# Conformer convolution with banded matrices over eight token phases and 16 features, exchanged through HBM; prefix transposes ahead of their strip; old rows copied whole

## The edit

The convolution's matrices change. The product u is written in eight token phases (token mod 8) per channel row, goes to a scratch tensor in HBM, and comes back with partitions made of 8 phases and 16 channels, one group of 16 channels at a time (eight reads a block). On this layout five banded 128 x 128 matrices per group, each with one tap per pair of phases, give the whole convolution: 8 groups x 5 matmuls of 209 columns (129 token columns, 16 x 5 for the decode sequences). POOL builds the bands in two halves a block, from taps that the host has laid out and SP loads. ACT evicts the result in 16 pieces a block, it goes to a second scratch tensor, and eight reads bring it back with channels on partitions, phases apart; the layer norm reads it so and puts tokens in order. Each half of a convolution stands between the matmul groups of the next block. POOL asks for a block's two weights at once; there are four weight slots.

In the prefix, transposes of two chunks stand ahead of a strip's matmuls and their sums behind it, in two PSUM banks by turns; the last ten chunks go with the first five x strips, whose order changes. The old rows go out whole (30 of 30), behind the Conformer work, and the host cuts the four. Column tiles of the z, output and MLP stages change (344, 344, 402), and `x1` lies in two areas.

```diff
-CT = [(0, 374), (374, 373), (747, 373)]
-YT = [(0, 364), (364, 363), (727, 363)]
+CT = [(0, 376), (376, 376), (752, 368)]
+YT = [(0, 344), (344, 344), (688, 402)]
+PW, PV = 133 + NS * 5, 129 + NS
-XORDER = [22, 23, 20, 21, 16, 17, 18, 19] + list(range(16))
+XORDER = [22, 23, 4, 5, 6, 7, 20, 21, 16, 17, 18, 19, 0, 1, 2, 3] + list(range(8, 16))
-NSL = 5
+NSL = 4
+PLEFT = {i: [divmod(22 + 2 * i + c, 8) for c in range(2)] for i in range(5)}
...
     for k in range(NK + 1):
-        if k < NK:
-            pts += [(x, k, t) for t in range(3) for x in "ga"]
+        tl = [(x, k, t) for t in range(3) for x in "ga"] if k < NK else [None] * 6
         if k:
-            pts += [("v", k - 1, t) for t in range(3)]
+            tl.insert(5, ("v", k - 1, 1))
+            tl.insert(3, ("v", k - 1, 0))
+        pts += [p for p in tl if p]
...
+            if i >= 9:
+                out += [("turn", *divmod(2 * (i - 9) + c, 8)) for c in range(2)]
             out.append(("strip", s, i))
+            if i >= 9:
+                out += [("sum", *divmod(2 * (i - 9) + c, 8)) for c in range(2)]
...
+        def conf_conv(k, half):
+            if half == 0:
+                e.wait_ge(UR.sem, UR.of(k))
+            e.wait_ge(POOL.sem, POOL.of(("band", k, half)))
+            for pair in range(2):
+                b = bank(3, "v", k, half, pair)
+                claim(b, (ACT, ("conv", k, half, pair)))
+                for j in range(2):
+                    g = 4 * half + 2 * pair + j
+                    for q in range(5):
+                        o = ((2 * pair + j) * 5 + q) * 128
+                        m = e.matmul(pb[b][:, j * 209:(j + 1) * 209], lhsT=band[:, o:o + 128], rhs=vb[:, g, q:q + 209], start=(q == 0), stop=(q == 4))
...
+                    if t == 0:
+                        e.wait_ge(VR.sem, VR.of("end"))
...
+                if a and b == 0:
+                    e.wait_ge(VW.sem, VW.of(a - 1))
+                for pair in range(2):
+                    e.wait_ge(PE.sem, PE.of(("conv", a, b, pair)))
+                    for j in range(2):
+                        g, p = 4 * b + 2 * pair + j, pb[BK["v", a, b, pair]]
+                        e.activation(out=ob[:, g, 0:129], in_=p[:, j * 209:j * 209 + 129], func=AF.Identity, bias=cfb[:, 8 * a + g:8 * a + g + 1], scale=1.0).then_inc(ACT.sem, ACT.up())
+                        e.activation(out=ob[:, g, 129:PV], in_=p[:, j * 209 + 129:j * 209 + 209].rearrange("p (s m) -> p s m", s=NS)[:, :, 4], func=AF.Identity,
...
-            if t == 0 and k >= 2:
-                e.wait_ge(PE.sem, PE.of(("conv", k - 2, 2)))
+            if t == 0 and k:
+                e.wait_ge(UW.sem, UW.of(k - 1))
+            phases = lambda ap: ap.rearrange("p (m h) -> p h m", h=8)
+            e.tensor_tensor(out=ub[:, :, c0 // 8:(c0 + m) // 8], in0=phases(pb[b][:, 0:m]), in1=phases(sgn[:, 0:m]), op=ALU.mult).then_inc(DVE.sem, DVE.up(("u", k, t)))
...
+        def build_band(k, half):
+            if k or half:
+                e.wait_ge(PE.sem, PE.of(("conv", k, 0, 1) if half else ("conv", k - 1, 1, 1)))
+            if half == 0:
+                e.wait_ge(TL.sem, TL.of(k))
+            own()
+            e.tensor_tensor(out=band.rearrange("p (i f) -> p i f", f=16), in0=delta.unsqueeze(1).to_broadcast([128, 160, 16]),
+                            in1=taps_t[:, 160 * half:160 * half + 160].unsqueeze(2).to_broadcast([128, 160, 16]), op=ALU.mult).then_inc(POOL.sem, POOL.up(("band", k, half)))
...
         def old_rows(k):
             e.wait_ge(OLD[0].sem, OLD[0].of(("c", k)))
+            if k:
+                e.wait_ge(UW.sem, UW.of(k - 1))
...
             if kind == "g" and b == 0:
                 ask(n + NSL)
-                n += 1
+                n += 2
                 old_rows(a)
...
+        def back(k):
+            e.wait_ge(VW.sem, VW.of(k))
+            src = scr_v[k].rearrange("(h f) (g m) -> h g f m", h=8, g=8)
+            for h in range(8):
+                e.dma_start(out=cfm[:, k, h, :], in_=src[h]).then_inc(VR.sem, VR.up("end", 16))
...
-        e.dma_start(out=o_cfold.rearrange("k p (q r) -> (k p) q r", r=26), in_=st_cfc.rearrange("k p (q r) -> (k p) q r", r=30)[:, :, 4:30]).then_inc(D2D.sem, D2D.up("all", 16))
...
             if kind == "a" and b == 2:
+                e.wait_ge(DVE.sem, DVE.of(("u", a, 2)))
+                e.wait_ge(POOL.sem, POOL.of(("oldu", a)))
+                e.dma_start(out=scr_u[a], in_=ub.rearrange("p h m -> p (h m)")).then_inc(UW.sem, UW.up(a, 16))
                 store_new(("c", a), o_cf[a], 94)
+                e.wait_ge(UW.sem, UW.of(a))
+                if a:
+                    e.wait_ge(PE.sem, PE.of(("conv", a - 1, 1, 1)))
+                src = scr_u[a].rearrange("(g f) (h m) -> g h f m", g=8, h=8)
+                for g in range(8):
+                    e.dma_start(out=vb[:, g, :], in_=src[g]).then_inc(UR.sem, UR.up(a, 16))
                 if a + 1 < NK:
                     load_old(("c", a + 1), st_cfc[a + 1], 480)
+            elif kind == "v" and b == 1:
+                e.wait_ge(ACT.sem, ACT.of(("conv", a, 1, 1)))
+                e.dma_start(out=scr_v[a], in_=ob.rearrange("p g m -> p (g m)")).then_inc(VW.sem, VW.up(a, 16))
+                if a + 1 < NK:
+                    e.wait_ge(POOL.sem, POOL.of(("band", a, 1)))
+                    e.dma_start(out=taps_t, in_=d_taps[a + 1]).then_inc(TL.sem, TL.up(a + 1, 16))
+                if a:
+                    back(a - 1)
...
+        back(NK - 1)
...
+        e.dma_start(out=o_cfold.rearrange("k p c -> (k p) c"), in_=st_cfc.rearrange("k p c -> (k p) c")).then_inc(D2D.sem, D2D.up("all", 16))
```

More of the change, by code:

```diff
@@ L148, in emit @@
     st_ssdc = dram_in("st_ssdc", [24, 128, NS * 3])
+    d_taps = dram_in("taps", [NK, 128, 320])
     st_cfc = dram_in("st_cfc", [NK, 128, NS * 30])
@@ L177, in take @@
             return a.bitcast(F32) if dt == F32 else a[:, 0:n]
-    B0, B1, B2, B3, B4, B5 = 0, 69760, 122080, 156960, 177440, 212800
-    x1 = Area(B0, B1).take(NK * TY).rearrange("p (k t) -> p k t", k=NK)
+    B0, B1, B2, B3, B4, B5 = 0, 69760, 122080, 159200, 175584, 212800
+    r0 = Area(B1 + 16 * TY * 2, B3)
+    x1 = [Area(B0 + k * TY * 4, B1).take(TY) for k in range(8)] + [r0.take(TY) for k in range(8)]
+    sgf = r0.take(TG)
+    pffn = r0.take(86 * 4).rearrange("p (s i) -> p s i", s=86)
     r0 = Area(B0, B1)
@@ L223, in emit @@
     at_small = r4.at
-    dtm, cs, decw = [r4.take(10 * H).rearrange("p (c h) -> p c h", c=10) for _ in range(3)]
+    dtm, ncs, decw = [r4.take(10 * H).rearrange("p (c h) -> p c h", c=10) for _ in range(3)]
     dec = r4.take(9 * H).rearrange("p (c h) -> p c h", c=9)
@@ L235, in emit @@
     wc = Area(at_w, B5)
-    upre = [wc.take(1056 + NS * 34, BF16) for _ in range(2)]
-    sgt = [wc.take(374) for _ in range(2)]
-    diag = wc.take(31 * 128, BF16).rearrange("p (i c) -> p i c", i=31)
+    ub = wc.take(8 * PW, BF16).rearrange("p (h m) -> p h m", h=8)
+    vb = wc.take(8 * PW, BF16).rearrange("p (g m) -> p g m", g=8)
+    ob = wc.take(8 * PV, BF16).rearrange("p (g m) -> p g m", g=8)
+    sgt = [wc.take(376) for _ in range(2)]
+    band = wc.take(4 * 5 * 128, BF16)
+    taps_t = wc.take(320)
     r0 = Area(tail0, B1)
@@ L295, in emit @@
     BK = {}
-    every = [PE, ACT, DVE, POOL, CONST, CASTC, SEL, *WL, *XL, *X1L, *OLD, *KP, *HFL, *HFS, HP_, PF, YS, D2D]
+    every = [PE, ACT, DVE, POOL, CONST, CASTC, SEL, *WL, *XL, *X1L, *OLD, *KP, *HFL, *HFS, UW, UR, VW, VR, TL, HP_, PF, YS, D2D]
     KEEP = {}
@@ L317, in prefix_steps @@
                 m += 1
-            if i >= 8:
-                out += [("state", (i - 8) // 4, 2 * ((i - 8) % 4) + c) for c in range(2)]
         out.append(("main_dt", 0, 0))
@@ L627, in program_pe @@
                 norm_tile(a)
-            elif kind == "state":
-                prefix_state(a, b)
+            elif kind == "turn":
+                prefix_turn(a, b)
+            elif kind == "sum":
+                prefix_sum(a, b)
             else:
@@ L1159, in program_dve @@
                 norm_tile(a)
-            elif kind == "state":
+            elif kind == "turn":
                 prefix_state(a, b)
-            else:
+            elif kind == "main_dt":
                 main_dt()
+            if (kind, b) == ("sum", 7):
+                prefix_end(a)
         for i, s in enumerate(XORDER):
+            for gc in PLEFT.get(i, ()):
+                prefix_state(*gc)
             x_strip(s, i)
-            if i < 2:
-                for c in range(4 * i, 4 * i + 4):
-                    prefix_state(3, c)
+            if i in (0, 4):
+                prefix_end(2 + i // 4)
             if i == 0:
@@ L1474, in _shared @@
     small["pssd"] = rows(np.concatenate([w("ssd_conv_w")[0], w("ssd_conv_b")], axis=0), 24)
-    small["pcf"] = rows(np.concatenate([w("cf_conv_w")[0], w("cf_conv_b"), w("cf_ln_w"), w("cf_ln_b")], axis=0), 16)
+    small["pcf"] = rows(np.concatenate([w("cf_conv_b"), w("cf_ln_w"), w("cf_ln_b")], axis=0), 16)
```

(9 more changed lines are left out.)

214 lines of the change are left out of this document (111 added, 103 removed).

## The computation

```python
proj = h @ w_in                                # z, x/B/C, dt, cf_a, cf_g
xbc = silu(causal_dwconv(xbc, ...)[0])         # width 4
y, ssm = ssd_scan(x, dt, A, B, C, h0)          # state space scan, chunked, 32 heads
u = cf_a * sigmoid(cf_g)
u, cf_buf = causal_dwconv(u, cf_buf0, w, b)    # width 31: y[t] = sum_i u[t - 30 + i] * w[i]
u = silu(layernorm(u))                         # over 2048 channels
out = concat([y, u]) @ w_out
```

## The kernel as it stood

| | |
|---|---|
| median of the runs | 3026.03 us |
| profiled execution | 3021.43 us |
| its span, slowest core (4) | 3020.3 us |
| the eight cores' spans | 3000.6 to 3020.3 us |
| mean granted TensorE clock by core | 0.899 to 0.907 |
| busy: PE, DVE, ACT, POOL | 82%, 46%, 22%, 15% |

### One profiled run, no edit

How to read it: one execution, slowest core, us unless ns; L and a number is a source line. 1 busy time by engine, 2 the same in 40 slices (tenths; PEclk the granted TensorE clock), 3 DMA queues, 4 the chain that set the end, 5 groups by cost and what they waited for, 6 DMA issues and landing times.

```text
span 3020.3 us, 43857 instructions; the slowest of 8 cores (3000.6 to 3020.3 us)
## 1 busy us (share of the span) xinstructions
PE 2485.4 (82%) x16252; PEld 1507.4 (50%) x16252; DVE 1385.5 (46%) x2330; ACT 666.5 (22%) x1429; POOL 449.7 (15%) x529
## 2 busy tenths in 40 slices
PE   3856669920679788887888899999999999999995
PEld 1322346610445455554554456646656665666663
DVE  3653336620355555556524521156642555245523
ACT  3431123310112121212126500022210222022211
POOL 0000000000444434434310000000000000000000
PEclk9977769955789889998899899989999999999997
DMA  7421115499432323233222454434444444444433
GB/s 205 112 47 28 28 23 89 76 32 22 80 81 62 85 68 81 62 71 78 75 40 43 88 129 70 70 61 75 76 69 73 76 75 67 71 81 75 71 62 130
DMA packets 132175, 219.45 MB, mean 73 GB/s; under 512 B 74016, under 2 KB 76448, under 8 KB 130592
## 3 DMA queue, kind: packets, MB, share of 16 engines
q0 software_dynamic: 37552, 133.64, 26.6%
q1 hardware_dynamic: 94416, 83.01, 15.5%
HBM read 320.60 MB, written 33.04 MB: 117 GB/s over the span
## 4 chain that ended last, share of the span: by engine, by line
PE 77%; DVE 9%; another core or an unknown queue 5%; issue 4%; ACT 3%; POOL 1%; DMA 1%; DVEq 0%; ACTq 0%; POOLq 0%; SPq 0%
PE pb L351 23%; PE pb L595 22%; PE pb L609 11%; PE pb L516 7%; PE pb L580 4%; PE pb L576 4%; DVE arena L962 2%; DVE arena L955 1%; PE pb L491 1%; DVE arena L1081 1%; DVE arena L1196 1%; DVE arena L1251 1%; PE pb L520 1%; DMA arena<-wdt 1%
## 5 line engine op out<-in xcount | busy, mean ns | idle before, releaser
L351 PE MATMUL pb<-arena 128*128 128x364 bf16 (+5 forms) x4096 | 788.2, 356 | 3.8 <-ACT arena L831 3.7
L595 PE MATMUL pb<-arena 128*128 128x363 bf16 (+1 forms) x4128 | 653.7, 320 | 4.6 <-DVE arena L1210 2.4
L351 PEld LDWEIGHTS pb<-arena 128*128 128x128 bf16 x4096 | 423.8, 105 | 347.3 <-issue 114.7
L595 PEld LDWEIGHTS pb<-arena 128*128 128x128 bf16 x4128 | 404.4, 98 | 253.5 <-issue 22.7
L962 DVE SCALAR_TENSOR_TENSOR arena<-arena 128x1120 f32<-128x1120 bf16 (+2 forms) x304 | 416.4, 1370 | 31.7
L609 PE MATMUL pb<-arena 128*128 128x363 bf16 (+1 forms) x2064 | 327.1, 321 | 12.9 <-DVE arena L1238 11.8
L959 DVE TENSOR_SCALAR arena<-arena 128x1120 f32<-128x1120 bf16 (+2 forms) x130 | 111.5, 857 | 392.1 <-ACT arena L878 230.5
L609 PEld LDWEIGHTS pb<-arena 128*128 128x128 bf16 x2064 | 203.7, 99 | 133.7 <-issue 18.1
L516 PE MATMUL pb<-arena 128*128 128x342 bf16 x1488 | 228.9, 312 | 6.5 <-POOL arena L1294 6.3
L488 PE MATMUL pb<-arena 128*128 128x4 bf16 x256 | 15.5, 165 | 228.1 <-POOL arena L1282 162.2
L871 ACT CAST arena<-pb 128x364 bf16<-128x364 f32 (+1 forms) x172 | 79.8, 464 | 518.4 <-PE pb L595 518.4
(11 more groups left out here) (183 smaller groups left out, 2328.9 us busy)
## 6 DMA issues: line engine op xcount, KB each, us to landing
arena<-w_in POOLq DMA_DIRECT2D x92, 512.0 KB, 5.2
arena<-w_up POOLq DMA_DIRECT2D x86, 512.0 KB, 5.3
arena<-st_ssm SPq DMA_DIRECT2D x64, 256.0 KB, 2.8
o_sssm<-arena SPq DMA_DIRECT2D x64, 256.0 KB, 2.1
arena<-w_out POOLq DMA_DIRECT2D x32, 512.0 KB, 6.4
arena<-w_down POOLq DMA_DIRECT2D x32, 448.0 KB, 4.8
arena<-xmt SPq DMA_DIRECT2D x5, 1792.0 KB, 8.3
arena<-xres SPq DMA_DIRECT2D x16, 545.0 KB, 16.0
```

The lines of the kernel that those rows point to most:

```text
L351: m = e.matmul(pb[b][:, 0:n], lhsT=w, rhs=x, start=(j == 0), stop=(j == len(pieces) - 1))
L595: m = e.matmul(pb[b][:, 0:n], lhsT=wv[:, j, :], rhs=h2T[:, j, c0:c0 + n], start=(j == 0), stop=(j == 15))
```

## Measured

Run time went down by 8.4%.

The changed kernel takes 2773.1 us (median of 3 runs, 2764.1 to 2863.4), 0.916 of the kernel before (95% interval 0.909 to 0.923); a second measurement on another chip gave 0.919 (0.915 to 0.923). In all comparisons here the few executions in which one die ran disturbed are left out. The forecast, 2660 us, was 113 too low, the range held the time. The profiled execution took 2764.1 us, its span 2763.1.

The account below looks back on a forecast made before the run. TensorE was taken to bound the Conformer stage, with a dead stretch behind one copy and TensorE and VectorE waiting on each other in the prefix. 3021.4 - 115 - 251 + 5 = 2660 us, range 2540 to 2800.

Parts of the forecast that it names:

- Prefix and x stage: Prefix strips, chunks and x strips: gain of 115 us (97 up to the time-step products, 18 after), bounds 60 and 130.
- Old rows in one piece: Copy of old Conformer rows, whole and behind the stage: 143.3 us of idle TensorE go; 187 us copy covered by z stage.
- After the stage: Start of the z stage: z sums wait for the last block's read-back, 5 us added.
- The stage: Dead stretch plus Conformer stage: 927 us become 676 (16 x 41, 5 for start, 15 for last exchange), gain 251.
- 33 us, under the period I expect: Conformer block: loop of write, reads, old rows, POOL, matmuls and scan takes 33 us, under the period but not far.
- forecast case: Conformer block period 35 to 48 us: 2564 to 2772 us, with prefix bounds 2545 to 2800; chance 0.78.
- The loop's own terms: Exchange loop per block: product 1 us, write about 4 behind reads 3, reads 6, old rows 2, POOL leaving them 16 later.
- Engine terms: Work per Conformer block: TensorE 28.5 us, VectorE 29.2, POOL 23.6, ACT 12.
- The convolution's matmul: Conformer convolution on TensorE: 40 matmuls of 209 columns at 100 ns, 4.0 us a block (1.8 to 6.2).
- the exchange takes the place of the diagonals: Rival, Conformer stage: reads and writes meet weights and states, groups take 15 us instead of 5, period 54, 2868 us; chance 0.08.
- conv matmuls wait on landed reads in every block: Sign against the prediction, Conformer convolution: it is wrong if matmuls wait for landed exchange reads in every block.
- the builds' hold on VectorE: POOL's band builds in the Conformer stage: about 1.7 us more VectorE time per block; wrong if beyond a few us.

Follow-up runs that it names:

- without the way in: Changed kernel with old rows ahead and two phase buffers, phase write and eight reads left out (Conformer values wrong); 2652.2 and 2654.1 us, 0.880 of the kernel before.
- the merged exchange: Changed kernel with groups of every eighth channel, so each way's eight reads become one DMA; ratio 0.912 to the kernel before.
- the old rows ahead: Changed kernel, but SP loads the next block's old rows ahead of a block's exchange, not behind its eight reads; 2741.3 us.
- the two together: Changed kernel with one DMA each way for the reads and the next block's old rows loaded ahead of the exchange; ratio 0.898 to the kernel before.
- the one trip: Changed kernel with old rows ahead and two phase buffers, phases sent by eight SBUF-to-SBUF DMAs, one DMA for the way back; 2670.6 us, ratio 0.885.

## Review

### Why the prediction was right, and where not

The sum against the profiled execution: 3021.4 - 115 - 251 + 5 = 2660, measured 2764.1, a miss of 104.

- **Prefix and x stage**: 115 forecast, 119.0 measured; 97 and 98.9 for the part up to the time-step products. Strips 9 us apart were forecast, 8.3 came. The wait did not return behind the strips.
- **Old rows in one piece**: no long idle stretch is left near the start of the stage (TensorE's longest wait in its first 50 us is 5.4), and alone it was worth 140 us of stage (143.3 forecast). The bound of 187 us for the copy was far too careful (26.2), at no cost.
- **After the stage**: +5 forecast, +15.6 measured (1495.0 against 1479.4). The z sums did wait for the last read-back, 11.0 us. The direction was right, the term a third of what came.
- **The stage**: here the prediction failed. It gave the stage 251 us, it got 154, and these 97 are nearly the whole miss (11 more come after the stage, the prefix gives 4 back). The step that failed is "33 us, under the period I expect": the exchange was costed as a loop beside the scan and left out of the period, which was taken from busy shares, 41. Measured, without the way in, the stage is 677 us; the forecast's 938 - 251 is 687. So the stage was right to 10 us for a kernel that has no way in, and 107 us are the exchange that was not covered. How much of that agreement is luck stays open: the builds, which the forecast had inside its busy shares, are worth 88 us of the same stage. That the range held the time is no proof of its mechanism either: its forecast case reached to a period of 48, and 48.4 came.
- **The loop's own terms** were mostly low, in the block shown, from 811.0 us, where VectorE takes its last value tile: write landed after 6.8 us (8 forecast, with product and wait), reads 12.4 more (6), old rows out of POOL at 21.8 us (16); the issue of eight reads, 3.2 us at the forecast's 0.4 each, held SP for 5.1 to 7.8 us; and round the whole loop, from write to write, 48.4 us on average (33). More weighty than the sizes was what hangs on them: the prediction did say that the states are queued behind the exchange in SP and the decays behind the old rows in POOL, but it gave neither a price. Of the 784 us, the merged exchange took away 15, the old rows ahead 24, the two together 52, the one trip (with old rows ahead, two buffers and one DMA back) 87.
- **Engine terms**: VectorE 30.2 us a block (29.2 forecast), POOL 24.5 (23.6), ACT 11.9 (12 forecast). TensorE 33.6 (28.5). The convolution's matmul was put at 100 ns. Two groups of the changed kernel and of the one-trip kernel, the table over each (columns as in the earlier trace rows; first the wait for the reads and the group behind it, then the one-trip kernel, whose stretch takes in one matmul more):

```profile
824.00:830.10 6.10, 0.00 (x0) 0.00 (x0) 1.06 (x2) 0.00 (x0) 0.00 (x0) 0.77 0.96 242
830.20:833.80 3.60, 3.60 (x20) 2.79 (x20) 0.00 (x0) 0.00 (x0) 3.04 (x3) 0.50 0.47 149
```

```profile
827.25:829.20 1.95, 1.95 (x21) 1.91 (x22) 1.95 (x12) 0.77 (x2) 1.23 (x2) 1.00 0.05 8
```

  TensorE stood idle for 6.5 us for the reads, and then ran its 20 matmuls at a granted 0.50, the 1.2 GHz level: 183 ns each. In the one-trip kernel, 0.3 us behind other matmuls, 20 take 1.97 us at 1.00, 98 ns each. So 100 ns was right at 2.4 GHz, and the mean in the changed kernel, 104.2 us / 640 = 163 ns, is the waiting's second price. The term is 6.5 us a block instead of 4.0, outside its bounds of 1.8 to 6.2.
- **The rivals**: "the exchange takes the place of the diagonals" named the mechanism and overpriced it (period 54, 2868; a sixteenth of the stage is 49.0 with start and end in it). By the Trainium skill's figure for a 64 KB transfer (DMA: Bandwidth & Descriptors, Bandwidth) the prediction had 2740 beside its 2660; the trace agrees in direction, as the reads took 12.4 us from the write's landing to the first matmul where the rows had given 6.

Of the two signs that the prediction named against itself, "conv matmuls wait on landed reads in every block" came true in 12 of 16; the builds' hold on VectorE was 4.3 us a block (69.4 / 16).

Three small slips in it carry no weight: a period of 67 gives 2660 + 26 x 16 = 3076 and not 3082, the period's range with the prefix bounds comes to 2549 and 2827 and not 2545 and 2800, and in the earlier trace rows the four VectorE operations end 1.3 us behind the build and not with it.

### What to carry to other kernels

When a dense operation goes that other engines used as cover, don't take the new period from busy shares alone: walk one block's loop through every in-order queue, and price what is queued behind each wait, not only the wait. Where a transposition across partitions goes through HBM, look for the one-trip form first: a wait for a landed write in the middle of a DMA queue delays everything issued behind it. And where removing one wait gains little, look who stands next in the same queue before the theory is dropped; here two removals that gave 15 and 24 us of the stage gave 52 together, in the profiled executions.

### What was not expected of the hardware

- Cutting an HBM write of 426 KB into pieces of 426 bytes made it land in 7.6 us instead of 4.5; as eight reads, the same pieces cost SP 5.1 to 7.8 us of issue, where the one DMA that wrote them took 0.37 us on that queue.
- Transfers of those pieces from SBUF to SBUF, 53 KB each, land 2.7 us after their issue; eight of them take the place of a write (4.5 us to landing) and eight reads in the one-trip kernel, which, with old rows ahead and two buffers, is 97 us faster.
- The same 3717 matmuls of the stage keep TensorE busy 538 us at a mean granted clock of 0.76 and 485 us at 0.84: with the lower clock of the waiting kernel the matmuls themselves were dearer.
